# Scores of the first two attention units inside the last projection tile, and spatial output products spread over every second attention unit

## The chip, the cores and the metric

The kernel runs on one core of one Trainium2 chip. The metric is the time of one execution on the device in microseconds (us). TensorE is the matmul engine, VectorE, ScalarE and GpSimd work elementwise, and SyncE (SP) issues most DMAs. Each engine runs its own instructions in the order of the program; between engines only semaphores order the work.

## The reference

A two-layer streaming encoder step, for a prompt of 1024 frames and a sample of 64 frames of a running stream (1088 columns in all, width 1024). Everything is float32.

```
layer 0:  h = rmsnorm(x);  q,k,v,u,g = split(h @ w_in);  u,g = gelu(u), gelu(g)
          att = stick_breaking(q, k, v)      # 8 heads of 64, causal, sample also reads 512 cached rows
          sg  = u * (tril(w_s) @ g + b_s)    # per chunk of 128 frames, 8 groups
          x  += concat(att, sg) @ w_out;     x += swiglu(rmsnorm(x))
layer 1:  x  += glu(gelu(S5(rmsnorm(x))));   x += swiglu(rmsnorm(x));   y = rmsnorm(x)

stick_breaking:  z = (q . k) / 8;  s = softplus(z), 0 above the diagonal
                 w[q,k] = exp(z[q,k] - sum of s[q,k'] over k' >= k);  out = w @ v
```

The outputs are y, the new k and v, the gated g of the sample and the final S5 states.

## The kernel before

Activations lie transposed: features on the 128 partitions, frames along the free axis. Every product of a weight with an activation is done with both operands cut into a high and a low part, as three matmuls (`three`, L255 to L261). ScalarE makes the high part of a weight slab of 128 x 1024 (`slab_hi`, L249), GpSimd the low part (`slab_lo`, L253).

**The projection.** `w_in` is 20 slabs. Tile t (slab t) is multiplied into three chunks of 384, 384 and 320 frames (`pe_single`); each lands in one of the PSUM banks 4 to 7 and is evicted by ScalarE (`in_evict`). After most tiles TensorE transposes a finished tile to token rows (`tok_pe`), ScalarE copies them out of banks 0 to 2 (`tok_act`) and SP stores them (`tok_store`). The tiles of k and q are stored to DRAM in two parts by GpSimd. Beside this VectorE prepares tables for the S5 layer (`prep_dve_block`), which GpSimd stores (`dE`, `dB`, `dC`); the last of these, a `dC`, is made under tile 17 and 18. Tile 19 is the last tile, of v.

**Attention.** A unit is one pair of heads, one block of up to 512 queries (half of the frames) and one block of 128 keys. `units` lists them; the first 16 are half 0: four pairs of heads, each with key blocks of 3, 2, 1, 0, whose query widths are 128, 256, 384 and 512. Scores of a unit are kept in banks 3 and 4, sums in banks 5 and 6, values in bank 7. Step i of the pipeline has TensorE do, in this order (`at_pe`, `at_pe_rest`): the suffix sums of unit i (`tri`, L762), the scores of unit i + 3 (`at_scores`, L750 to L754), the values of unit i - 1 (`at_values`, L774), and, when VectorE has subtracted the sums from the scores (`at_dve_t`, L702), the complement of the sums (`comp`, L762). VectorE copies scores out of PSUM (`at_dve_c`, L711) and forms softplus and its high part for unit i + 2 (`at_dve_s`, L719, L723); ScalarE makes the weights' Exp of unit i and Abs, Exp, Ln for unit i + 3 (`at_act`); GpSimd the low part of softplus for unit i + 2 (`at_pool`, L735). So steps -3, -2 and -1 have only the scores of units 0, 1 and 2 and what follows of them.

The keys and queries of a unit come from DRAM. `kq_first` loads those of pair 0, half 0: six DMAs of 256 KB into `kS` and `qS`, counted on semaphore `k0_in`; SP issues them in its loop over slabs after `xg_free`, which waits until all the stores of tables, k, q and cache rows have landed, because the buffers lie in the same memory. GpSimd's `at_pool_make` waits for the same, then makes the mask, the triangle, its complement and an identity (`at_made`).

**The order of the middle.** The plan of what follows the projection is a list of slots, `SLOTS`. Each engine goes through it in order (`mid_pe`, `mid_act`, `mid_pool`, `mid_dve`, `mid_sp`) and takes from each slot its part: the attention steps under "at", the product groups under "groups", and side work. All of them but TensorE start with `products_done`: all 60 chunks of the projection done. `some_steps()` gives the next step. The kinds of group that matter here are `outS`, the spatial half of the output projection for the frames of half 0: 8 groups, m = 0 to 7, each of 12 matmuls of 512 columns, in PSUM banks 0 to 2 in turn. Their right-hand side is loaded from DRAM (`mst_in`) and cut (`ms_hi`, `ms_lo`, L1189, L1260) in slot 0. VectorE adds each result to `x` (`evict_dve`, L1314), which waits until `x` has been loaded again (`x_load`, 2 MB, semaphore `x_in0`). When a slot has one group and a step, TensorE does the first half of the group, then the complement, then the second half.

In the kernel before, slots 0 to 2 hold steps -3 to -1 (slot 0 also the cut), slot 3 holds groups m = 0 to 3 and no step, slots 4 to 7 hold m = 4 to 7 with steps 0 to 3, and slots 8 to 20 hold steps 4 to 16 alone; from slot 21 on the attention half of the projection (`outA`) goes along.

Of the kernel before, what the change touches and what calls it, by code (L numbers as in the profile page):

```python
# [70 lines left out]
def build(nc, A, O):  # L71
    with ExitStack() as ctx:
# [199 lines left out]

        FIRST = [(t, c) for c in range(NC) for t in range(2)]
        IN_ORDER = FIRST + [(t, c) for t in range(2, IN_TILES) for c in range(NC)]
        IN_NO = {tc: v for v, tc in enumerate(IN_ORDER)}

        def in_done(t):
# [614 lines left out]
        new_slot(at=some_steps())  # L892
        new_slot(at=some_steps())
        ts = [slab(w_out[:, 4:8, 2 * j * P:2 * (j + 1) * P]) for j in range(4)]
        new_slot([group("outS", 0, 0, m, [ts[m // 2]]) for m in range(4)])
        for m in range(4, 8):
            new_slot([group("outS", 0, 0, m, [ts[m // 2]])], at=some_steps())
        while step_no[0] <= NA:
            new_slot(at=some_steps())
# [272 lines left out]

        def mid_act(act):
            products_done(act)
            other_table = True
            for no, S in enumerate(SLOTS):
                if no == FIRST_DENSE:
                    front_done(act)
# [12 lines left out]
                    nc.scalar.preload_act_table_set("natural_log_exp_and_others")  # L1191
                    other_table = False
                for i in S["at"]:
                    at_act(act, i)
                for f in S["prx"]:
                    pre_act(act, f)
                for F in S["sv"]:
# [49 lines left out]
                    out_take(act, tt, 1)  # L1247

        def mid_pool(pool):
            products_done(pool)  # L1250
            pre_zero(pool)
            for no, S in enumerate(SLOTS):
                if no == FIRST_DENSE:
                    front_done(pool)
                for t in S["slabs"]:
                    slab_lo(pool, t)
                for i in S["ms"]:
                    half, cs, src = mst_cut(i)
                    pool.wait_ge(sem("ms_hi"), i + 1)
                    pool.tensor_tensor(hl[half][:, cs], src, hh[half][:, cs].bitcast(F32), ALU.subtract).then_inc(sem("ms_lo"), 1)  # L1260
                for i in S["at"]:
                    at_pool(pool, i)
                for i in S["ys"]:
                    if i % 2 == 0:
                        split_lo(pool, i)
                for g in S["groups"]:
                    if G[g]["kind"] == "up":
                        n, half = G[g]["n"], G[g]["half"]
                        b = ring(G[g]["layer"], half, G[g]["m"])
                        o = G[g]["s"] - HALF[half][0]  # L1270
                        pool.wait_ge(sem("hid_hi"), hid(g) + 1)
                        pool.tensor_tensor(rl[:, b, o:o + n], fb2[:, pair_no[g] % 2, 0:n], rh[:, b, o:o + n].bitcast(F32), ALU.subtract  # L1272
                                           ).then_inc(sem("hid_lo"), 1)
                for e, g, q in S["sq"]:
                    n = G[g]["n"]
                    if SQ[e][1]:
                        a = adds[e]
                        pool.wait_ge(sem("m_sq"), e + 1)
                        if a:
                            pool.wait_ge(sem("m_add"), a)  # L1280
                        pool.tensor_tensor(msum[:, q % 2, 0:n], msum[:, q % 2, 0:n], nsq[:, a % 2, 0:n], ALU.add).then_inc(sem("m_add"), 1)
                for q, f in S["nt"]:
                    k, half, c = NORMS[q]
                    if q in SPLIT_NO:
                        s, n = HCH[half][c]
                        u_ = KD * SPLIT_NO[q] + f
                        o = cols_of(half, f, s, n)
                        pool.wait_ge(sem("m_hi"), u_ + 1)
                        pool.tensor_tensor(hl[half][:, o], nf[:, u_ % 2, 0:n], hh[half][:, o].bitcast(F32), ALU.subtract).then_inc(sem("m_lo"), 1)
# [24 lines left out]
                dve.tensor_tensor(xo, out, xo, ALU.add).then_inc(sem("use_v"), 1)  # L1314

        def mid_dve(dve):
            products_done(dve)
            for no, S in enumerate(SLOTS):
                if no == FIRST_DENSE:
# [11 lines left out]
                for g in gs[0:cut1]:  # L1331
                    evict_dve(dve, g)
                for i in at[-1:]:
                    at_dve_c(dve, i)
                for g in gs[cut1:cut2]:
                    evict_dve(dve, g)
                for i in at[-1:]:
                    at_dve_s(dve, i)
                for f in S["prx"]:
                    pre_dve(dve, f)  # L1340
                for F in S["sc"]:
# [119 lines left out]
        def mid_pe(pe):  # L1461
            pe.wait_ge(sem("at_made"), 4)
            pe.wait_ge(sem("acc_used"), NC * IN_TILES)
            for no, S in enumerate(SLOTS):
                gs, at = S["groups"], S["at"]
                if no == FIRST_DENSE:
                    pe.wait_ge(sem("kv_used"), kv_taken(len(TOKS)))
                for i in at[:-1]:
                    at_pe(pe, i)
                    at_pe_rest(pe, i)  # L1470
                for i in at[-1:]:
                    at_pe(pe, i)
                side = side_pe(pe, S)
                for n, g in enumerate(gs):
                    if n % max(1, len(gs) // 2) == 0:
                        next(side, None)
                    if at and len(gs) == 1:
                        dense_pe(pe, g, lambda: at_pe_rest(pe, at[-1]))
                        continue
                    if at and n == len(gs) // 2:  # L1480
                        at_pe_rest(pe, at[-1])
                    dense_pe(pe, g)
                if at and not gs:
                    at_pe_rest(pe, at[-1])
                for _ in side:
                    pass
                for h in S["os"]:
                    out_sum(pe, h)
                for tt in S["ot"]:
                    out_pe(pe, tt)  # L1490
                for _ in S["fin"]:
                    fin_pe(pe)
# [685 lines left out]
        def _(sp):  # L2178
# [16 lines left out]
            for t in range(4, IN_TILES + 5):  # L2195
                if t < IN_TILES + 4:
                    load_slab(sp, t, in_slab(t) if t < IN_TILES else SRC[t - IN_TILES])
                if t == IN_TILES + 2:
                    xg_free(sp)
                    kq_first(sp)  # L2200
                if t - 4 in TOK_AT:
                    tok_store(sp, TOK_AT.index(t - 4))
                if t == 15 or 17 <= t < 20:
                    cache_load(sp, max(0, t - 16))
            mid_sp(sp, 2)
            sp.wait_ge(sem("y_out0"), 16 * 5)
            sp.wait_ge(sem("y_out1"), 16 * 4)
# [3 lines left out]
        def _(pool):  # L2211
# [35 lines left out]
            for t in range(IN_TILES):  # L2247
# [9 lines left out]
                if t in TOK_AT and TOKS[TOK_AT.index(t)][0] == "c":  # L2257
                    cache_pool(pool, TOK_AT.index(t))
                prep_stores(t, 1)
            at_pool_make(pool)  # L2260
            mid_pool(pool)

        @block.scalar
        def _(act):
# [43 lines left out]
            for t in range(2, IN_TILES):  # L2308
# [11 lines left out]
                    act.wait_ge(sem("mix_f"), NC * (t // 2 - 1))  # L2320
                for c in range(NC):
                    in_evict(act, t, c)
                if t in TOK_AT:
                    tok_act(act, TOK_AT.index(t))
                if 2 <= t <= 8 and t % 2 == 0:
# [45 lines left out]
        def _(pe):  # L2371
# [34 lines left out]
            tok_pe(pe, 0)  # L2406
            for t in range(2, IN_TILES):
                for c in range(NC):
                    pe_single(pe, t, c)
                if t in TOK_AT:  # L2410
                    tok_pe(pe, TOK_AT.index(t))
                if 2 <= t <= 8 and t % 2 == 0:
                    mix_pe(pe, t // 2 - 1)
# [28 lines left out]
```

## Time and profile before

| | |
|---|---|
| median of 3 runs | 2604.73 us (2598.69 to 2604.85) |
| profiled execution | 2603.96 us, span 2602.2 us |
| TensorE busy | 2507.4 us, 15914 matmuls |
| GpSimd, VectorE, ScalarE busy | 1306.8, 1174.0, 925.6 us |
| mean granted clock of TensorE | 0.98 of 2.4 GHz |
| share of the chain that ended last | PE 88%, DVE 4%, POOL 3%, DMA 2% |

The profile is a record of one execution. Its span goes from the first instruction to the last; 1.8 us of the execution's time lie around it. PE is a matmul of TensorE, PEld a load of its weights, DVE is VectorE, ACT ScalarE, POOL GpSimd, SPq the DMA queue of SP. L762 is line 762 of the kernel. A granted clock of 1.00 is 2.4 GHz, one of 0.50 is 1.2 GHz; a value between them is a mean over a stretch that has both.

### The profile page before, as it was taken

The page shows a single profiled execution, that of the slowest core. Times are in us where ns is not written, and L with a number is a line of the kernel's source. Part 1 is how long each engine was busy: PE and PEld are TensorE (multiplying, and loading weights), DVE is VectorE, ACT ScalarE, POOL GpSimd, SP SyncE. Part 2 cuts the span into 40 slices and gives each one's busy share as a digit, 9 for nine tenths or more (in the row PEclk, how much of TensorE's full clock was granted, in tenths as well). Part 3 has the DMA queues.
Part 4 walks back from the last instruction along what each step waited for, and adds up shares of the span by engine and source line. Part 5 has one row for each costly group of instructions (what it writes and reads, how often), then busy time and mean ns, then how long its engine had stood idle before and what let it go on. Part 6 is the DMA issues. An engine that isn't in the chain of part 4 may idle for free.

```text
span 2602.2 us, 39434 instructions
## 1 busy us (share of the span) xinstructions
PE 2507.4 (96%) x15914; PEld 2258.5 (87%) x15914; DVE 1174.0 (45%) x2082; ACT 925.6 (36%) x1334; POOL 1306.8 (50%) x840
## 2 busy tenths in 40 slices
PE   8999989899999999999999998999999989999998
PEld 6999866677778878999999988788888979999998
DVE  6899468655632132443434414435435133233223
ACT  5323467655642332322222423222324234211213
POOL 5465545545446554543444556444445455444444
PEclk9999999899999999999999999999999999999999
DMA  6228872244325544434444332455553223322222
GB/s 190 77 97 324 249 178 71 76 138 119 93 67 182 163 155 131 140 114 137 131 122 138 86 96 72 150 157 151 151 154 100 83 73 101 94 82 82 82 82 70
DMA packets 413732, 322.46 MB, mean 124 GB/s; under 512 B 86560, under 2 KB 370144, under 8 KB 412400
## 3 DMA queue, kind: packets, MB, share of 16 engines
q1 hardware_dynamic: 406464, 292.07, 38.3%
q0 software_dynamic: 5936, 26.69, 2.6%
q8 instruction: 128, 2.10, 0.3%
q10 hardware_dynamic: 1152, 1.18, 0.1%
q14 instruction: 52, 0.43, 0.0%
HBM read 258.78 MB, written 61.10 MB: 123 GB/s over the span
## 4 chain that ended last, share of the span: by engine, by line
PE 88%; DVE 4%; POOL 3%; DMA 2%; issue 1%; ACT 1%; SPq 0%; POOLq 0%; DVEq 0%; ACTq 0%
PE ps L259 26%; PE ps L260 25%; PE ps L261 25%; PE ps L762 3%; PE ps L774 2%; PE ps L1644 1%; PE ps L1640 1%; POOL wlo L253 1%; PE ps L754 1%; PE ps L750 1%; PE ps L1621 1%; DMA mst<-mT 1%; DVE fbuf L345 1%; PE ps L1532 0%; DMA xA<-xs 0%
## 5 line engine op out<-in xcount | busy, mean ns | idle before, releaser
L253 POOL TENSOR_TENSOR wlo<-raw,whi 128x1024 fp32r<-128x1024 f32 x332 | 799.6, 2412 | 700.5 <-ACT whi L249 699.2
L259 PE MATMUL ps<-hB,whi 128*128 128x320 f32 (+1 forms) x1792 | 534.2, 298 | 3.4 <-POOL lB L1811 3.2
L260 PE MATMUL ps<-lB,whi 128*128 128x320 f32 (+1 forms) x1792 | 531.3, 297 | 0.0
L261 PE MATMUL ps<-hB,wlo 128*128 128x320 f32 (+1 forms) x1792 | 531.3, 296 | 0.0
L249 ACT ACTIVATE whi<-raw 128x1024 fp32r<-128x1024 f32 x332 | 346.2, 1052 | 507.0 <-PE ps L261 398.6
L1302 DVE TENSOR_TENSOR fb<-ps,ab 128x512 f32<-128x512 f32 (+2 forms) x156 | 83.6, 536 | 828.2 <-PE ps L261 732.8
L259 PE MATMUL ps<-rh,whi 128*128 128x512 f32 (+2 forms) x1056 | 356.6, 338 | 24.5 <-POOL rl L1272 17.9
L259 PE MATMUL ps<-hA,whi 128*128 128x512 f32 x896 | 358.9, 401 | 7.6 <-DVE xA L1314 3.8
L260 PE MATMUL ps<-lA,whi 128*128 128x512 f32 x896 | 352.3, 393 | 0.0
L261 PE MATMUL ps<-hA,wlo 128*128 128x512 f32 x896 | 351.7, 393 | 0.0
L260 PE MATMUL ps<-rl,whi 128*128 128x512 f32 (+2 forms) x1056 | 349.3, 331 | 0.0
L261 PE MATMUL ps<-rh,wlo 128*128 128x512 f32 (+2 forms) x1056 | 348.8, 330 | 0.0
L259 PEld LDWEIGHTS ps<-hB,whi 128*128 128x128 f32 x1792 | 341.0, 190 | 6.0 <-POOL lB L1811 3.7
L260 PEld LDWEIGHTS ps<-lB,whi 128*128 128x128 f32 x1792 | 341.2, 190 | 0.4 <-issue 0.2
L261 PEld LDWEIGHTS ps<-hB,wlo 128*128 128x128 f32 x1792 | 341.0, 190 | 0.0
L1314 DVE TENSOR_TENSOR xB<-ps,xB 128x256 f32<-128x256 f32 (+1 forms) x368 | 166.9, 457 | 206.5 <-PE ps L261 206.5
L1210 ACT ACTIVATE ab<-ps 128x512 f32<-128x512 f32 (+2 forms) x156 | 73.5, 472 | 512.3 <-PE ps L261 512.3
L259 PEld LDWEIGHTS ps<-rh,whi 128*128 128x128 f32 x1056 | 202.7, 192 | 47.2 <-issue 23.1
L1272 POOL TENSOR_TENSOR rl<-fb,rh 128x512 fp32r<-128x512 f32 (+2 forms) x132 | 136.5, 1034 | 209.1 <-DVE rh L1307 209.1
L259 PEld LDWEIGHTS ps<-hA,whi 128*128 128x128 f32 x896 | 170.1, 190 | 60.3 <-issue 19.2
L261 PEld LDWEIGHTS ps<-rh,wlo 128*128 128x128 f32 x1056 | 202.6, 192 | 14.6
L260 PEld LDWEIGHTS ps<-rl,whi 128*128 128x128 f32 x1056 | 202.8, 192 | 12.8 <-issue 0.2
(318 smaller groups left out, 3842.5 us busy)
## 6 DMA issues: line engine op xcount, KB each, us to landing
raw<-in_ffn_w_gate SPq DMA_DIRECT2D x88, 512.0 KB, 3.9
raw<-in_ffn_w_up SPq DMA_DIRECT2D x88, 512.0 KB, 3.9
raw<-in_ffn_w_down SPq DMA_DIRECT2D x88, 512.0 KB, 3.3
raw<-in_ssm_w_glu SPq DMA_DIRECT2D x32, 512.0 KB, 4.1
raw<-in_ab_w_in SPq DMA_DIRECT2D x20, 512.0 KB, 4.4
raw<-in_ab_w_out SPq DMA_DIRECT2D x16, 512.0 KB, 3.9
bt<-dBT SPq DMA_DIRECT2D x16, 512.0 KB, 5.1
tm<-dT SPq DMA_DIRECT2D x16, 512.0 KB, 4.2
```

The lines of the kernel that those rows point to most:

```text
L249: act.activation(whi[:, slot(t), :], raw[:, t % 2, :], ACT.Copy).then_inc(sem("w_hi"), 1)
L253: pool.tensor_tensor(wlo[:, slot(t), :], raw[:, t % 2, :], whi[:, slot(t), :].bitcast(F32), ALU.subtract).then_inc(sem("w_lo"), 1)
L259: pe.matmul(out, wh, rh, start=first, stop=False)
L260: pe.matmul(out, wh, rl, start=False, stop=False)
L261: return pe.matmul(out, wl, rh, start=False, stop=last)
L345: dve.scalar_tensor_tensor(fbuf[:, e % 4, 0:n], xf, cols[:, f:f + 1], rf, ALU.mult, ALU.mult).then_inc(sem("n_f"), 1)
L762: mm = pe.matmul(out, mat[:], r, start=mat is tri and u["first"] and j == 0, stop=True, skip_group_check=True)
L774: mm = pe.matmul(out, vv[:, u["vb"], 64 * a:64 * a + 64], tz[:, i % 4, a, 0:u["w"]], start=u["first"], stop=True, skip_group_check=True)
L1210: act.activation(ab2[:, h % 2, 0:n], ps[:, G[g]["bank"], 0:n], ACT.Silu if G[g]["kind"] == "gate" else ACT.Sigmoid).then_inc(sem("use_a"), 1)
L1272: pool.tensor_tensor(rl[:, b, o:o + n], fb2[:, pair_no[g] % 2, 0:n], rh[:, b, o:o + n].bitcast(F32), ALU.subtract).then_inc(sem("hid_lo"), 1)
L1302: dve.tensor_tensor(fb2[:, h % 2, 0:n], out, ab2[:, h % 2, 0:n], ALU.mult).then_inc(sem("use_v"), 1)
L1314: dve.tensor_tensor(xo, out, xo, ALU.add).then_inc(sem("use_v"), 1)
```

## The change

- In tile 19 TensorE does the scores of unit 0 ahead of chunk 0 and those of unit 1 ahead of chunk 1 (`EARLY` is the two steps -3 and -2). VectorE and GpSimd take their parts of these steps ahead of `products_done`, ScalarE takes them after its evictions of chunks 0 and 1, with the table of functions loaded there.
- GpSimd's `at_pool_make` is moved from behind its whole loop over tiles to the end of its iteration for tile 18, ahead of the low part of slab 21.
- SP's `xg_free` and `kq_first` are moved from the iteration for slab 22 (behind its load) to the one for slab 21 (behind its load and the token store of that iteration).
- Step 0 gets slot 3 for itself; slot 4 holds groups m = 0 and 1; m = 2 to 7 go with steps 2, 4, 6, 8, 10 and 12, and steps 1, 3, 5, 7, 9, 11 have no group.

```diff
+        EARLY = (-3, -2)
...
         ts = [slab(w_out[:, 4:8, 2 * j * P:2 * (j + 1) * P]) for j in range(4)]
-        new_slot([group("outS", 0, 0, m, [ts[m // 2]]) for m in range(4)])
-        for m in range(4, 8):
+        new_slot(at=some_steps())
+        new_slot([group("outS", 0, 0, m, [ts[m // 2]]) for m in range(2)])
+        for m in range(2, 8):
+            new_slot(at=some_steps())
             new_slot([group("outS", 0, 0, m, [ts[m // 2]])], at=some_steps())
...
         def mid_act(act):
             products_done(act)
-            other_table = True
+            other_table = False
...
                 for i in S["at"]:
-                    at_act(act, i)
+                    if i not in EARLY:
+                        at_act(act, i)
...
         def mid_pool(pool):
+            for i in EARLY:
+                at_pool(pool, i)
             products_done(pool)
...
         def mid_dve(dve):
+            for i in EARLY:
+                at_dve_c(dve, i)
+                at_dve_s(dve, i)
             products_done(dve)
...
                 for i in at[-1:]:
-                    at_pe(pe, i)
+                    if i not in EARLY:
+                        at_pe(pe, i)
...
             for t in range(4, IN_TILES + 5):
                 if t < IN_TILES + 4:
                     load_slab(sp, t, in_slab(t) if t < IN_TILES else SRC[t - IN_TILES])
-                if t == IN_TILES + 2:
-                    xg_free(sp)
-                    kq_first(sp)
                 if t - 4 in TOK_AT:
                     tok_store(sp, TOK_AT.index(t - 4))
                 if t == 15 or 17 <= t < 20:
                     cache_load(sp, max(0, t - 16))
+                if t == IN_TILES + 1:
+                    xg_free(sp)
+                    kq_first(sp)
...
                 prep_stores(t, 1)
-            at_pool_make(pool)
+                if t == IN_TILES - 2:
+                    at_pool_make(pool)
             mid_pool(pool)
...
                 for c in range(NC):
                     in_evict(act, t, c)
+                    if t == IN_TILES - 1 and c < len(EARLY):
+                        if c == 0:
+                            nc.scalar.preload_act_table_set("natural_log_exp_and_others")
+                        at_act(act, EARLY[c])
...
             for t in range(2, IN_TILES):
                 for c in range(NC):
+                    if t == IN_TILES - 1 and c < len(EARLY):
+                        if c == 0:
+                            pe.wait_ge(sem("at_made"), 4)
+                            pe.wait_ge(sem("acc_used"), NC * t)
+                        at_scores(pe, EARLY[c] + LEAD)
                     pe_single(pe, t, c)
```

## Rows read from the trace of the kernel before

**Rows 1.** The page: busy time, share of the span and instructions by engine.
```profile
PE 2507.4 (96%) x15914; PEld 2258.5 (87%) x15914; DVE 1174.0 (45%) x2082; ACT 925.6 (36%) x1334; POOL 1306.8 (50%) x840
```

**Rows 2.** Timeline, TensorE: start us, us, engine line op, operands [idle before, releaser].
```profile
293.03 0.42 PE L259 MATMUL ps<-hhi,whi 128*128 128x384 f32 x1
...
311.68 0.44 PE L750 MATMUL ps<-qS,kS 128*128 128x384 f32 x1 [0.79 <-DVE tz L711]
...
316.88 0.77 PE L259 MATMUL ps<-hA,whi 128*128 128x512 f32 x1 [3.50 <-POOL lA L1260]
...
331.72 0.50 PE L259 MATMUL ps<-hA,whi 128*128 128x512 f32 x1 [3.81 <-DVE xA L1314]
```

**Rows 3.** Windows: busy PE, PEld, DVE, ACT, POOL, then granted clock, DMA, GB/s.
```profile
311.00:313.00 2.00, 1.32 (x6) 1.30 (x6) 0.63 (x1) 0.00 (x0) 1.94 (x1) 0.78 1.04 280
...
321.00:323.00 2.00, 2.00 (x8) 1.59 (x7) 1.50 (x3) 1.97 (x3) 1.09 (x1) 0.66 1.08 246
...
335.00:337.00 2.00, 2.00 (x11) 1.72 (x10) 0.64 (x2) 0.00 (x0) 2.00 (x1) 0.74 0.00 0
```

**Rows 4.** TensorE's timeline: starts of steps 0, 2, 3, 4, 8, 15, 16.
```profile
336.16 0.22 PE L762 MATMUL ps<-sphi,tri 128*128 128x128 f32 x1
...
345.85 0.33 PE L762 MATMUL ps<-sphi,tri 128*128 128x384 f32 x1
...
351.53 0.39 PE L762 MATMUL ps<-sphi,tri 128*128 128x512 f32 x1
...
357.11 0.22 PE L762 MATMUL ps<-sphi,tri 128*128 128x128 f32 x1
...
372.04 0.33 PE L762 MATMUL ps<-sphi,tri 128*128 128x128 f32 x1
...
400.39 0.50 PE L762 MATMUL ps<-sphi,tri 128*128 128x512 f32 x1 [0.61 <-POOL splo L735]
...
403.23 0.33 PE L762 MATMUL ps<-sphi,tri 128*128 128x128 f32 x1
```

**Rows 5.** Windows: steps 4 to 15.
```profile
357.11:403.30 46.19, 38.85 (x206) 27.47 (x204) 35.65 (x49) 34.58 (x51) 20.48 (x13) 0.93 0.58 135
```

**Rows 6.** Timeline, DMA queue of SP.
```profile
290.84 0.37 SPq L242 DMA_DIRECT2D raw<-in_ab_w_out  x1
293.13 0.66 SPq L540 DMA_DIRECT2D kS<-kH  x1
...
296.43 0.61 SPq L546 DMA_DIRECT2D qS<-qH  x1
...
311.25 1.46 SPq L1115 DMA_DIRECT2D mst<-mT  x2
...
317.47 0.61 SPq L546 DMA_DIRECT2D qA<-qH  x1
318.12 0.61 SPq L1127 DMA_DIRECT2D xA<-xs  x1
```

**Rows 7.** Timeline, GpSimd: the last table store, the first and the last constant.
```profile
287.82 0.55 POOL L2155 DMA_DIRECT2D dC<-co  x1 [5.57 <-DVE co L2114]
...
297.94 0.21 POOL L643 MEMSET vv<- 128x128 f32 x1
...
300.44 0.29 POOL L661 CAST dnegr<-esp 128x128 fp32r<-128x128 f32 x1
```

**Rows 8.** Waits of SP, 280 to 320 us: us in total, times, longest.
```profile
SPq L481 <- DMA dC<-co: 1.3, 1, 1.3
```

**Rows 9.** DMA issues, 293 to 302 us: KB each, median us from issue to landing.
```profile
qS<-qH SPq DMA_DIRECT2D x2, 256.0 KB, 5.2
```

**Rows 10.** The same, 311 to 331.5 us.
```profile
mst<-mT SPq DMA_DIRECT2D x2, 256.0 KB, 3.5
...
qA<-qH SPq DMA_DIRECT2D x2, 256.0 KB, 7.3
```

**Rows 11.** Timeline, VectorE: the first evictions into `x`.
```profile
330.97 1.89 DVE L1314 TENSOR_TENSOR xA<-ps,xA 128x512 f32<-128x512 f32 x3 [5.22 <-DMA xA<-xs]
```

More of the change, by code:

```diff
@@ L1261, in mid_pool @@
                 for i in S["at"]:
-                    at_pool(pool, i)
+                    if i not in EARLY:
+                        at_pool(pool, i)
                 for i in S["ys"]:
@@ L1333, in mid_dve @@
                 for i in at[-1:]:
-                    at_dve_c(dve, i)
+                    if i not in EARLY:
+                        at_dve_c(dve, i)
                 for g in gs[cut1:cut2]:
@@ L1337, in mid_dve @@
                 for i in at[-1:]:
-                    at_dve_s(dve, i)
+                    if i not in EARLY:
+                        at_dve_s(dve, i)
                 for f in S["prx"]:
@@ L1471, in mid_pe @@
                 for i in at[-1:]:
-                    at_pe(pe, i)
+                    if i not in EARLY:
+                        at_pe(pe, i)
                 side = side_pe(pe, S)
```

## The prediction

> **What bounds the kernel now.** I read first the page's busy shares: TensorE is busy for 96% of the span, the next engine for half of it [rows 1]. Moving work can only pay where TensorE idles or runs at its lower clock, so I cut out the stretch that the change touches, from the start of the last projection tile (293.03 us) to that of attention unit 16 (403.23 us) [rows 2, 4]; behind it both kernels issue the same work. Three kinds of loss stand there.
> 1. From about 305 to 331.7 us TensorE waits for the last token copies, up to 0.79 us between the first scores, 3.50 us for the low part of the first spatial tile (`ms_lo`), and 3.81 us for `x` to land, which the evictions of the spatial groups need [rows 2].
> 2. Around these waits the granted clock is 1.2 GHz instead of 2.4. The slice 311 to 313 has a mean of 0.78 (0.9 us at half), 321 to 323 has 0.66 (1.4 us at half), 335 to 337 has 0.74 (1.0 us at half) [rows 3]: slow from 312.1 to 322.4, and again until 336.0 us. The engine had been back at dense work for 5.5 us (from 316.88) and 4.3 us (from 331.72) when the clock rose.
> 3. In the attention steps without groups (4 to 15) TensorE waits for the chain of the other engines: from 357.11 to 403.30 us it is busy for 38.85 of 46.19 us [rows 5].
>
> **Part 1: scores of units 0 and 1 inside tile 19.** They take TensorE about 0.6 and 0.8 us (for each of two heads two products and a mask, 0.06 to 0.17 us apart); the work is the same, only its place changes. They now stand ahead of chunks 0 and 1 of tile 19, so TensorE, in order, needs at 293.05 us what it had needed after 308. Two things may be late.
> - The four constants (`at_made`). GpSimd makes them from 297.94 to 300.73 us [rows 7], once `xg_free` holds. Moved ahead of the split of slab 21 they are ready 2.8 us after that point, at about 295.9 us.
> - Keys and queries of unit 0: `kq_first`, six DMAs of 256 KB on semaphore `k0_in`. SP's issues are moved past `load_slab` 22 and `tok_store` 13. But before, SP issued slab 22 at 290.84 and then still waited for `dC` to land [rows 6, 8]; GpSimd issues that store at 287.82, as soon as VectorE has made it [rows 7]. The wait is in `xg_free`, so passing slab 22 brings nothing: the first issue stays at 293.13 us and the last at 296.43 [rows 6]. They land 5.2 us after issue [rows 9], at 301.6 us. TensorE has work until 293.05 and so waits 8.65 us, the semaphore counted. Nothing hides this: behind the first scores stand tile 19, the last tokens and all the rest. Bounds: landing after 3.5 us, as `mst` did, gives 6.9 us; after 7.3 us, as `qA` did, 10.7 [rows 10].
>
> The trace prices these loads by itself: 1.5 MB from first issue to last landing takes 8.5 us [rows 6, 9]. The Trainium skill ("DMA: Bandwidth & Descriptors", section "Anatomy of one DMA — SWDGE (gpsimd) path") fits a DMA by about 2.0 us and its bytes at 436 GB/s. By that the six would end some 5.6 us after the first issue, an estimate, and the sum below would be 3 us smaller. The row is slower, and I go by the row.
>
> After 8.65 us of idling the clock falls, as it did around both waits above. Going by the two rises seen, TensorE runs its first 4.9 us at half: 2.4 us lost. Bounds: 0.5 us (no more than the 1.0 us at half in the slice 335 to 337) and 5.1 (a spell of 10.3 us, as the first). Tile 19 and all that hangs on it end later by 8.65 + 1.4 + 2.4 = 12.45 us.
>
> What is relieved: VectorE's copies, the activations and the table load of units 0 and 1 lie under tile 19. None of them ended a TensorE wait beyond the short ones between the scores.
>
> **Part 2: between tile 19 and `x`.** I count in times of the kernel before, that is, without the 12.45 us; every issue here hangs on the last `acc_ready` and the last token copies, so the frame moves as one. Tokens end at 309.0, then come scores 2 and step 0 as a slot of its own (suffix sums, scores 3, complement), some 4 us with short waits on VectorE. `ms_lo` comes at 316.88 as before, because SP issues `mst` at 311.25, behind the stores of the last tokens [rows 6]. So step 0 comes free inside that wait. Then groups m = 0 and 1 run, slow as before, to 324.8. Step 1's sums, scores 4 (the last `qA` load, issued 317.47, lands at about 325 [rows 6, 10]) and values 0 end at 326.9.
>
> Then the new order bites: VectorE has the evictions of m = 0 and 1 in its queue ahead of step 1, and they wait for `x`, issued 318.12 [rows 6], landed 330.97 [rows 11]. Two evictions and step 1's subtraction, 0.65 us each by the row (1.89 for three) [rows 11], and a semaphore later, at 333.1, TensorE gets to its complement. It waited 6.2 us where it had waited 3.81; behind the evictions VectorE also holds back the copy of scores 4 and the softplus of unit 3. Another slow spell follows, again 2.4 us lost.
> Step 1's rest takes 0.5 us, step 2 with its group 5.68 (345.85 to 351.53 before [rows 4]), so step 3 starts at 333.1 + 0.5 + 5.7 + 2.4 = 341.7. It had started at 351.53: 9.8 us earlier, but with five groups left instead of one.
>
> **Part 3: the spread groups.** A group is 12 matmuls at 0.227 us: 2.73 us. Step 15 without one takes 2.84 us (400.39 to 403.23), steps 4 to 7 14.93, steps 8 to 15 31.19 [rows 4]; with step 3 like step 15, steps 3 to 15 take 48.96 us bare. Five groups (m = 3 to 7) are put among them. One costs 2.73 us if nothing hides it. At the other end all idling of the step is used: a period of four steps is 15.6 us with TensorE busy for 12.95 (38.85 / 3 [rows 5]), or 11.85 at full clock (the mean of 0.93 is 6.5 us at half, 3.2 lost in three periods). Two groups make 17.3 to 18.4 us of pure TensorE work of that, so 0.85 to 1.4 us each. Steps 0 to 3, with four groups, took 20.95 us [rows 4], 5.4 over a bare period, or 1.35 each. I take 1.4, since evictions on VectorE, slabs on ScalarE and their low parts on GpSimd now fall into the same periods; all three idle longer than these take, but sit in the chain. So unit 16 starts at 341.7 + 49.0 + 5 x 1.4 = 397.7 instead of 403.2: 5.5 us gained; 8.3 with 0.85, and 1.1 lost with 2.73.
>
> **Sum.** 12.45 - 5.5 = +6.9 us. The profiled execution took 2603.96 us (span 2602.2); with the sum 2610.9. The median of the runs shown is 0.8 us higher: I say 2611.
>
> **Rivals.**
> - *Forecast, chance 0.46.* TensorE waits for `kq_first`, and spreading returns less than that costs: 2611, own range 2606 to 2612.5.
> - *The slow clock outlasts the wait; 0.30, the slower side.* Place: tile 19. A spell of 10.3 us at 1.2 GHz there, as the first one before, loses 5.1 us instead of 2.4, and one of 15 us 7.5: 2614 to 2616. It decides from 1.8 us of half rate beyond my 4.9, since each us costs half of one and 0.9 us is missing to the bound of 0.3%. For it: that long spell began after waits far shorter than 8.65 us. Against: both rises came at most 5.5 us after dense work resumed. Groups that hide nothing end on the same side: +6.6 us more, 2617.5.
> - *The wait isn't there; 0.14.* If `xg_free` holds well ahead of 293 us and the loads go out behind `tok_store` 12, they land before tile 19; then part 1 costs 1.4 us and the whole is 1.4 - 5.5 = -4.1: 2600 to 2601. Against it stands SP's recorded wait for `dC`, and VectorE's work that feeds `dC` is untouched.
> - *The spreading pays in full; 0.10.* No wait for the loads, groups at 0.85 and no slow spell behind `x` (-2.4): 1.4 - 8.3 - 2.4 = -9.3, so 2595. It needs all my costs to be wrong. Against: the queue order on VectorE is in the code.
>
> **Numbers.** A measurement of this kernel can tell 0.3%, 7.8 us, from no change: 2597 to 2612.5 is "same". The forecast and the third case fall there, less 0.08 for a forecast that close to the bound (the runs shown span 6 us): same 0.52, slower 0.38, faster 0.10. The range is 2600 to 2619: it takes in the slower case with its dearest groups and the third case, and leaves out the fourth.
>
> **What would show it.** Right, if TensorE's first scores idle 7 to 11 us with the `qS` loads as releaser while SP's first `kS` issue lies near 293.1; if the clock is at half in the slices behind; if VectorE's first `xA` eviction still waits for its DMA and the complement behind it ends a TensorE wait of about 6 us; if periods of four steps take 17 to 19 us. Wrong, if `kS` is issued near 285 us, if no TensorE wait over 3 us stands ahead of tile 19, or if steps with a group last 2.7 us more than bare ones.

## The result, and the profile after

The changed kernel is slower: 2614.53 us (median of seven runs, 2609.66 to 2618.5) against 2602.76 us for the kernel before in the same comparison (seven runs, 2598.25 to 2604.85). The ratio is 1.0048, with a 95% interval of 1.0036 to 1.0059. The forecast was 2611 us, 6.9 us more than before; about 12 us came. The profiled execution took 2614.58 us, its span is 2612.8 us: 10.6 us longer than before.

The page of the changed kernel, part 1 (it answers to [rows 1]):

```profile
PE 2508.8 (96%) x15914; PEld 2259.8 (86%) x15914; DVE 1179.2 (45%) x2082; ACT 925.6 (35%) x1334; POOL 1310.7 (50%) x840
```

TensorE has the same 15914 matmuls and is busy for only 1.4 us more. What grew is time in which it waits. Its timeline shows where (start, duration, engine, line, operands, and in brackets the idling before it with its releaser):

```profile
290.90 1.14 PE L381 MATMUL ps<-ident,zst 128*128 128x128 f32 x9
...
300.94 0.45 PE L751 MATMUL ps<-qS,kS 128*128 128x128 f32 x1 [8.89 <-DMA qS<-qH]
...
316.39 1.14 PE L381 MATMUL ps<-ident,zst 128*128 128x128 f32 x9
...
328.30 0.77 PE L259 MATMUL ps<-hA,whi 128*128 128x512 f32 x1 [1.94 <-POOL lA L1266]
...
345.72 0.58 PE L763 MATMUL ps<-sphi,comp 128*128 128x256 f32 x1 [6.00 <-DVE tz L703]
...
353.87 0.39 PE L763 MATMUL ps<-sphi,tri 128*128 128x512 f32 x1
...
356.59 0.33 PE L763 MATMUL ps<-sphi,tri 128*128 128x128 f32 x1
...
370.45 0.44 PE L763 MATMUL ps<-sphi,comp 128*128 128x384 f32 x1 [1.12 <-DVE tz L703]
...
375.37 0.33 PE L763 MATMUL ps<-sphi,tri 128*128 128x128 f32 x1
...
394.15 0.33 PE L763 MATMUL ps<-sphi,tri 128*128 128x128 f32 x1
...
408.54 0.69 PE L763 MATMUL ps<-sphi,comp 128*128 128x384 f32 x1 [2.81 <-DVE tz L703]
...
415.11 0.33 PE L763 MATMUL ps<-sphi,tri 128*128 128x128 f32 x1
```

The first line is the transposes of tokens 13, the last work ahead of tile 19; the third is those of tokens 14, where tile 19 is done. 353.87 is step 3 of attention, 356.59 step 4, 375.37 step 8, 394.15 step 12, 415.11 step 16. To compare kernels I measure from the first of these lines to the last, 124.21 us here. Before, the same stretch ran from 292.13 to 403.23 us [rows 4], 111.10 us, with tile 19 done at 304.97. The 13.1 us between the two fall into three parts, which are those of the prediction:

| part | before | after | difference | forecast |
|---|---|---|---|---|
| 1: tokens 13 to the end of tile 19 | 12.84 | 25.49 | +12.65 | +12.45 |
| 2: end of tile 19 to step 3 | 46.56 | 37.48 | -9.08 | -9.8 |
| 3: step 3 to step 16 | 51.70 | 61.24 | +9.54 | +4.3 |
| sum | 111.10 | 124.21 | +13.1 | +6.9 |

The changed kernel reached the stretch 1.2 us earlier, and what follows it is 1.3 us shorter, so the span grew by 10.6. TensorE does the same there. The windows from step 16 to the end of the span, first of the kernel before, then of the one after (length, busy time of PE, PEld, DVE, ACT and POOL with instructions, granted clock, DMA share, GB/s):

```profile
403.23:2602.20 2198.97, 2135.47 (x13676) 1919.95 (x13674) 868.88 (x1627) 744.54 (x1019) 1090.94 (x635) 0.98 0.38 113
```

```profile
415.11:2612.80 2197.69, 2134.98 (x13676) 1918.90 (x13674) 868.91 (x1627) 744.22 (x1018) 1091.95 (x635) 0.98 0.38 113
```

**Part 1 came out at the forecast's size.** TensorE idles 8.89 us for the queries of unit 0 (8.65 forecast). SP issues `kS` at 291.36 us, 5.51 us behind the store of `dC` at 285.85; before, it was 5.31 us [rows 6, 7]. So the earlier place in SP's program bought nothing. Windows of the changed kernel behind the wait:

```profile
301.00:303.00 2.00, 2.00 (x9) 2.00 (x9) 0.42 (x1) 0.00 (x0) 0.00 (x0) 0.50 1.14 348
303.00:305.00 2.00, 2.00 (x8) 2.00 (x8) 0.00 (x0) 0.00 (x0) 0.00 (x0) 0.50 0.60 213
305.00:307.00 2.00, 2.00 (x12) 2.00 (x11) 0.00 (x0) 0.00 (x0) 0.00 (x0) 0.85 0.00 0
```

The granted clock is 0.50 (1.2 GHz) until about 305.6 us, 4.7 us behind the restart; 4.9 was forecast. The six loads took 9.5 us from first issue to last landing (291.36 to about 300.9), 1.0 us more than the 8.5 of [rows 6, 9]. That the wait is still near 8.65 us is partly luck: TensorE ran out of work 0.7 us behind the first issue (at 292.05 us), where the forecast had it 0.1 us ahead, and the two misses nearly cancel.

The Trainium skill ("DMA: Bandwidth & Descriptors", section "Anatomy of one DMA — SWDGE (gpsimd) path") gives a fit for one DMA on GpSimd's path, and the prediction's estimate of 5.6 us applies it to the six as if they were one; these are issued by SP, and the measured 9.5 us lie well above it.

**Part 2 came out close to the forecast.** `ms_lo` releases the groups 11.91 us behind the end of tile 19, the very distance of before (316.88 - 304.97), so step 0 ran inside that wait and 1.94 us of it are left. The complement of step 1 waits 6.00 us (6.2 forecast). VectorE's timeline after shows why:

```profile
343.79 1.29 DVE L1321 TENSOR_TENSOR xA<-ps,xA 128x512 f32<-128x512 f32 x2 [6.49 <-DMA xA<-xs]
344.99 0.68 DVE L703 TENSOR_TENSOR tz<-tz,ps 128x512 f32<-128x512 f32 x1
```

The two evictions of the groups stand in VectorE's queue ahead of step 1's subtraction (L703) and wait for `x`; TensorE goes on only behind the latter.

**Part 3 is where the forecast failed.** Steps 3 to 15 took 61.24 us, where 56.0 were forecast (48.96 bare and five groups at 1.4). All waits of TensorE from 353 to 416 us that end with a subtraction:

```profile
PE ps L763 <- DVE tz L703: 5.0, 3, 2.8
```

They stand in steps 6, 10 and 14. Each of the three has a stretched instruction at VectorE, and the low part of a weight slab at GpSimd beside it. VectorE and GpSimd, timelines after:

```profile
365.53 1.22 DVE L720 SCALAR_TENSOR_TENSOR esp<-tz,esp 128x1024 f32<-128x1024 f32 x1
366.78 2.76 DVE L724 CAST sphi<-esp 128x1024 fp32r<-128x1024 f32 x1
369.46 0.94 DVE L703 TENSOR_TENSOR tz<-tz,ps 128x768 f32<-128x768 f32 x1
...
384.31 1.22 DVE L720 SCALAR_TENSOR_TENSOR esp<-tz,esp 128x1024 f32<-128x1024 f32 x1
385.56 2.76 DVE L724 CAST sphi<-esp 128x1024 fp32r<-128x1024 f32 x1
...
403.52 3.38 DVE L720 SCALAR_TENSOR_TENSOR esp<-tz,esp 128x1024 f32<-128x1024 f32 x1
406.93 0.69 DVE L724 CAST sphi<-esp 128x1024 fp32r<-128x1024 f32 x1
```

```profile
365.86 3.13 POOL L253 TENSOR_TENSOR wlo<-raw,whi 128x1024 fp32r<-128x1024 f32 x1 [0.91 <-ACT whi L249]
...
384.64 3.13 POOL L253 TENSOR_TENSOR wlo<-raw,whi 128x1024 fp32r<-128x1024 f32 x1 [0.92 <-ACT whi L249]
...
403.42 2.40 POOL L253 TENSOR_TENSOR wlo<-raw,whi 128x1024 fp32r<-128x1024 f32 x1 [0.91 <-ACT whi L249]
```

The low part of a weight slab (L253) runs exactly while VectorE makes the softplus (L720) and its cast (L724) of a 1024-column unit. The cast, 0.69 us at 406.93 with GpSimd done, took 2.76 us at 366.78: it ended 0.55 us behind GpSimd's end at 368.99. The softplus, 1.22 us at 365.53, took 3.38 us at 403.52, begun 0.10 us behind GpSimd's start, and ended 1.08 us behind GpSimd's end. The reverse stands there too: GpSimd's own 2.40 us became 3.13 where the softplus had started first.

VectorE is late by about 2.1 us each time. TensorE's third wait is longer (2.81 us against 1.12) because step 14 has no group; in steps 6 and 10 it does half a group, some 1.7 us, ahead of the complement.

The Trainium skill ("SBUF — State Buffer", section "Who interferes with whom") states that VectorE and GpSimd share a pair of SBUF ports, and that whichever of the two issues first holds it for its whole instruction while the other is blocked. It names as users on VectorE's side the casts that run in a two-port mode, and operations with two inputs in SBUF when the GpSimd operation reads SBUF. The trace agrees in the pairs above: the first cast, the third softplus and the first low part each end within 0.2 us of the other's end plus their own undisturbed time.

At the end of the last of these waits the clock falls as well. Windows after:

```profile
407.00:409.00 2.00, 0.46 (x1) 0.46 (x2) 2.00 (x3) 0.48 (x1) 1.29 (x1) 0.75 0.79 230
...
409.00:411.00 2.00, 2.00 (x6) 1.46 (x6) 1.65 (x3) 1.94 (x4) 1.31 (x2) 0.50 0.98 282
...
413.00:415.00 2.00, 2.00 (x8) 0.81 (x6) 0.46 (x1) 1.06 (x1) 0.00 (x0) 0.54 0.00 0
```

The spell at 1.2 GHz lasts from 408.0 to 414.8 us. TensorE works in it from 408.54 on, so it costs half of 6.3 us, 3.1 us.

A spell of this length is not what such a wait costs each time. In e2, e3, e4 and e5 below the wait in step 14 is 2.69, 2.19, 2.70 and 2.68 us, the granted clock is at half for 3.4 us around or behind its end, and steps 3 to 15 take 59.81, 60.74, 59.36 and 60.16 us instead of 61.24. So 0.5 to 1.9 us of the loss in part 3 are bad luck of this execution or this kernel.

### The profile page after: what moved, and what is told of

The parts are those of the page before. It is cut to its first block, busy times and chain, and to the rows that moved or that the text cites. A ratio compares the mean times of both kernels' runs of the same rounds, so it can differ in the third digit from the quotient of the medians.

```text
span 2612.8 us, 39435 instructions
## 1 busy us (share of the span) xinstructions
PE 2508.8 (96%) x15914; PEld 2259.8 (86%) x15914; DVE 1179.2 (45%) x2082; ACT 925.6 (35%) x1334; POOL 1310.7 (50%) x840
## 4 chain that ended last, share of the span: by engine, by line
PE 87%; DVE 6%; POOL 2%; DMA 2%; issue 2%; ACT 1%; SPq 0%; POOLq 0%; DVEq 0%; ACTq 0%
PE ps L259 26%; PE ps L261 25%; PE ps L260 25%; PE ps L763 3%; PE ps L775 2%; PE ps L1657 1%; PE ps L1653 1%; PE ps L755 1%; PE ps L751 1%; PE ps L1634 1%; POOL wlo L253 1%; DVE fbuf L346 1%; DMA xA<-xs 1%; PE ps L1545 0%; DVE nf L1385 0%
## 5 line engine op out<-in xcount | busy, mean ns | idle before, releaser
L253 POOL TENSOR_TENSOR wlo<-raw,whi 128x1024 fp32r<-128x1024 f32 x332 | 801.4, 2418 | 692.6 <-ACT whi L249 691.2
```

The source lines that it names most:

```text
L253: pool.tensor_tensor(wlo[:, slot(t), :], raw[:, t % 2, :], whi[:, slot(t), :].bitcast(F32), ALU.subtract).then_inc(sem("w_lo"), 1)
```

## The experiments

Ten kernels ran in three comparisons, with medians for the kernel before of 2604.17 us (first four), 2603.13 us (next four) and 2602.2 us (last two). "Stretch" is tokens 13 to step 16, as above.

| kernel | ratio to before, 95% interval | stretch us | against before |
|---|---|---|---|
| before | 1 | 111.10 | |
| after | 1.0048, 1.0036 to 1.0059 | 124.21 | +13.1 |
| e1, early scores alone | 1.0043, 1.0028 to 1.0058 | 125.65 | +14.6 |
| e2, spreading alone | 1.0003, 0.9993 to 1.0013 | 112.15 | +1.1 |
| e3, scores later | 1.0002, 0.9991 to 1.0013 | 112.68 | +1.6 |
| e4, the moves undone | 1.0036, 1.0022 to 1.0050 | 122.84 | +11.7 |
| e5, evictions later | 1.0051, 1.0037 to 1.0064 | 121.27 | +10.2 |
| e6, slabs two steps later | 1.0014, 1.0005 to 1.0023 | 117.56 | +6.5 |
| e7, e3 + e5 + e6 | 0.9954, 0.9941 to 0.9968 | 101.57 | -9.5 |
| e8, scores later still | 0.9953, 0.9941 to 0.9966 | 99.39 | -11.7 |
| e9, later scores, no spreading | 1.0013, 1.0005 to 1.0022 | 115.72 | +4.6 |
| e10, repairs without early scores | 0.9974, 0.9964 to 0.9984 | 105.29 | -5.8 |

**e1: the early scores alone.** The changed kernel with the slots of before.

```diff
-        new_slot(at=some_steps())
-        new_slot([group("outS", 0, 0, m, [ts[m // 2]]) for m in range(2)])
-        for m in range(2, 8):
-            new_slot(at=some_steps())
+        new_slot([group("outS", 0, 0, m, [ts[m // 2]]) for m in range(4)])
+        for m in range(4, 8):
```

> The slots of the kernel before (m = 0 to 3 in one slot, m = 4 to 7 with steps 0 to 3), with the early scores of the change. Theory (two separate costs: the early scores wait for their loads, and the spread groups cost more than they hide): TensorE waits about 8.9 us ahead of tile 19, runs some 5 us at half clock, and tile 19 ends 12.6 us later; the wait for ms_lo and the one for x stay as they were, so nearly all of it reaches the end: +11 to +13 us on the kernel before. Rival (the early scores are nearly neutral, the loss is in the slots): 0 to +4 us.

Measured: 1.0043, some 11 us slower, as expected. The whole loss of the change comes with the early scores. Part 1 takes 27.24 us (291.83 to 319.07), 14.4 more than before, with a wait of 9.71 us for the queries. From there to step 16 it takes 98.41 us, against 98.26 before. One term of the expectation failed: the wait for `ms_lo` did not stay at 3.50 us but took 7.3, because the scores no longer stand in front of it.

**e2: the spreading alone.** The kernel before with the slots of the change.

> The slots of the change (step 0 alone, m = 0 and 1 together, m = 2 to 7 with every second step), with the scores of units 0 and 1 where the kernel before has them. Theory: no wait ahead of tile 19. The softplus of unit 0 is only made behind the cut of the spatial tiles, so step 0 holds up groups 0 and 1 until about 325.5 us, and x has nearly landed when they are done; steps 4 to 15 take 18.8, 18.8 and about 20 us a period as in the changed kernel, against 14.9 to 15.6. Sum: 0 to +4 us on the kernel before. Rival (the slots carry the loss): +8 us or more. Rival (the spread pays when the early scores don't disturb it): -3 us or less.

Measured: no difference (1.0003). Periods of four steps take 18.8 us (346.61, 365.41, 384.26 us), as in the changed kernel, and steps 3 to 15 take 59.81 us, so part 3 is about as dear without any early scores. Step 0 cannot be used as filling here either; its sums wait themselves:

```profile
324.74 0.48 PE L762 MATMUL ps<-sphi,tri 128*128 128x128 f32 x1 [12.46 <-POOL splo L735]
```

**e3: the scores of units 0 and 1 inside tile 19, but later.** Unit 0 ahead of chunk 2, unit 1 behind the last chunk; ScalarE's activations follow.

```diff
-                    if t == IN_TILES - 1 and c < len(EARLY):
-                        if c == 0:
-                            pe.wait_ge(sem("at_made"), 4)
-                            pe.wait_ge(sem("acc_used"), NC * t)
-                        at_scores(pe, EARLY[c] + LEAD)
+                    if t == IN_TILES - 1 and c == 2:
+                        pe.wait_ge(sem("at_made"), 4)
+                        pe.wait_ge(sem("acc_used"), NC * t)
+                        at_scores(pe, 0)
...
+                if t == IN_TILES - 1:
+                    at_scores(pe, 1)
```

> The changed kernel with the scores of unit 0 ahead of chunk 2 of tile 19 (instead of chunk 0) and those of unit 1 behind chunk 2; by then, 301 us, the loads of kS and qS have landed. Theory: the TensorE wait of 8.9 us and the slow clock behind it are gone, all else as in the changed kernel: 9 to 12 us faster than the changed kernel, so within 3 us of the kernel before. Rival (the wait only moves, or the slots carry the loss): 0 to 4 us faster than the changed kernel.

Measured: 1.0002, some 12 us faster than the change, as expected. The stretch from tokens 13 to the end of tile 19 falls from 25.49 to 14.77 us: the two chunks now in front cover the landing. The whole stretch gives back 11.5 of the 13.1 us, 10.7 of them here, which shows that the wait with its slow spell is the price of part 1.

**e4: the two moves in the queues undone.** `xg_free` and `kq_first` stand behind the load of slab 22 again, the constants behind the split of slab 21.

```diff
+                if t == IN_TILES + 2:
+                    xg_free(sp)
+                    kq_first(sp)
...
-                if t == IN_TILES + 1:
-                    xg_free(sp)
-                    kq_first(sp)
...
-                if t == IN_TILES - 2:
-                    at_pool_make(pool)
+            at_pool_make(pool)
```

> The changed kernel with SP's xg_free and kq_first back behind load_slab 22, and GpSimd's constants back behind the low part of slab 21. Theory (the loads are held by the landing of the last dC store, not by their place in SP's queue; the constants are ready before the loads either way): the first kS issue stays within 0.5 us of 8 us behind the dC issue less 2.5, that is some 5.4 us behind it, TensorE's wait stays 8.5 to 9.5 us, and the time is that of the changed kernel within 1.5 us. Rival (passing slab 22 had brought the loads forward): 2 us slower or more.

SP's timeline in e4:

```profile
290.53 0.37 SPq L242 DMA_DIRECT2D raw<-in_ab_w_out  x1
292.80 0.66 SPq L541 DMA_DIRECT2D kS<-kH  x1
```

Here `kS` follows the store of `dC` (287.51 us) by 5.29 us, with the slab's load issued in between; the changed kernel has 5.51. TensorE's wait is 9.26 us. The move buys nothing clear of the spread: the kernels that have it (the change, e1, e5, e6) wait 8.8 to 9.7 us. The interval (1.0022 to 1.0050) overlaps that of the change. That its stretch is 1.4 us shorter comes from part 3 (59.36 us against 61.24), where the slow spell is 3.4 us long and not 6.8.

**e5: the evictions of groups 0 and 1 behind step 1's subtraction.**

```diff
+            held_back = []
...
-                for g in gs[cut2:]:
+                if not at and gs and G[gs[0]]["kind"] == "outS":
+                    held_back = gs
+                    continue
+                for g in held_back + gs[cut2:]:
                     evict_dve(dve, g)
+                held_back = []
```

> The changed kernel with VectorE's evictions of groups m = 0 and 1 queued behind its parts of step 1 instead of ahead of them. Theory (these evictions hold step 1 until x has landed): TensorE's 6.0 us wait ahead of the complement of step 1 goes. But ScalarE has slab 24, whose load lands only behind x, in its queue ahead of step 1's Exp, so the values of unit 1 still wait until about 0.6 us behind the landing of that slab: a wait of some 3 to 4 us stays, and step 3 starts 1.5 to 3 us earlier than in the changed kernel. Rival (it is the landing of x alone and nothing is gained): under 0.5 us. Rival (all 6 us are gained): step 3 starts 5 us earlier or more.

Measured: 1.0051, nothing gained in the time. In the trace step 3 comes 35.82 us behind the end of tile 19 instead of 37.48, 1.7 us earlier, as the expectation had it (1.5 to 3). The wait of 6.00 us is gone from the complement of step 1, and another stands at the values of unit 1, longer than the 3 to 4 us expected. TensorE in e5, and then ScalarE in e5:

```profile
347.10 1.12 PE L775 MATMUL ps<-tz,vv 128*64 128x256 f32 x4 [6.05 <-ACT tz L669]
```

```profile
345.47 1.06 ACT L249 ACTIVATE whi<-raw 128x1024 fp32r<-128x1024 f32 x1 [7.82 <-DMA raw<-in_ab_w_out]
346.43 0.61 ACT L669 ACTIVATE tz<-tz 128x512 f32<-128x512 f32 x1
```

ScalarE's exponentials of unit 1 stand behind the split of slab 24, whose load lands only at about 345.4 us. Two queues had the same fault, an instruction that waits for a late DMA ahead of one in the chain, and the first hid most of the second.

**e6: the splits of slabs 25 to 27 two steps later.** Both ScalarE's and GpSimd's parts move.

```diff
-            if t < NSLAB and (t - 4 < IN_TILES or last_slot[t - 4] < n):
+            if t < NSLAB and (t - 4 < IN_TILES or last_slot[t - 4] < n) and n >= {25: 11, 26: 15, 27: 19}.get(t, 0):
```

> The changed kernel with the cuts of slabs 25, 26 and 27 (ScalarE's high, GpSimd's low part) two slots later, at steps 7, 11 and 15 instead of 5, 9 and 13. Theory (GpSimd's low part of a slab runs beside VectorE's softplus or cast for the widest unit, which then takes up to 2.1 us longer and delays the subtraction that TensorE's complement waits for): VectorE's cast over 1024 columns takes 0.7 us again instead of 2.76, TensorE's waits of 1.12, 1.12 and 2.81 us in steps 6, 10 and 14 go, steps 4 to 15 take 3 to 5 us less, and the kernel is 3 to 6 us faster than the changed one. Rival (the groups are pure TensorE work and cost this anyway): within 1 us.

Measured: 1.0014, some 9 us better than the change by the two ratios, where 3 to 6 were expected. GpSimd, VectorE and the waits of TensorE (355 to 410 us) in e6:

```profile
373.58 2.38 POOL L253 TENSOR_TENSOR wlo<-raw,whi 128x1024 fp32r<-128x1024 f32 x1 [0.70 <-ACT whi L249]
```

```profile
367.02 1.22 DVE L720 SCALAR_TENSOR_TENSOR esp<-tz,esp 128x1024 f32<-128x1024 f32 x1
368.27 0.69 DVE L724 CAST sphi<-esp 128x1024 fp32r<-128x1024 f32 x1
```

```profile
PE ps L763 <- DVE tz L703: 0.7, 1, 0.7
```

The cast is back at 0.69 us, GpSimd's low part at 2.38, and the waits for L703 fall from 5.0 to 0.7 us. Windows of steps 3 to 15, first after, then e6:

```profile
353.87:415.11 61.24, 54.40 (x280) 39.66 (x278) 49.67 (x58) 39.48 (x55) 27.44 (x16) 0.94 0.58 137
```

```profile
355.36:409.10 53.74, 50.85 (x279) 37.81 (x278) 43.40 (x58) 39.47 (x55) 24.27 (x15) 1.00 0.61 144
```

7.5 us less: about 4.0 of idling (6.84 to 2.89) and 3.5 of busy time, the latter mostly because the spell at 1.2 GHz does not come. Against e4 and e5, where that spell was 3.4 us long, it is 5.6 and 6.4 us less. VectorE and GpSimd are busy for 6.3 and 3.2 us less; of that, one of the 16 GpSimd instructions has moved past the end of the window. The expectation had 3 to 5 us for these steps: it had not counted the spell that hung on the third wait.

**e7: e3, e5 and e6 together, slab 24 two steps later too.**

```diff
-            if t < NSLAB and (t - 4 < IN_TILES or last_slot[t - 4] < n):
+            if t < NSLAB and (t - 4 < IN_TILES or last_slot[t - 4] < n) and n >= {24: 7, 25: 11, 26: 15, 27: 19}.get(t, 0):
...
```

> Late scores (ahead of chunk 2 and behind it), evictions of m = 0 and 1 behind step 1, and the cuts of slabs 24 to 27 two slots later (24 at step 3). If the three losses are separate they add up: about 9 us from the loads, 3 to 6 from x (slab 24 no longer stands ahead of step 1's Exp), 3 to 5 from the slabs: unit 16 starts 5 to 8 us earlier than in the kernel before, counted from the token copies ahead of tile 19; the time is 0.2 to 0.4% below the kernel before. Rival (the waits only move to the next late thing): at most 0.1% below it.

Measured: 2590.22 us, ratio 0.9954. This is faster than both kernels, by 12 us against before and some 24 against the change. The busy shares of e7's page, and TensorE's timeline in e7:

```profile
PE 2498.5 (97%) x15914; PEld 2252.3 (87%) x15914; DVE 1170.6 (45%) x2082; ACT 925.7 (36%) x1334; POOL 1307.3 (51%) x840
```

```profile
301.51 0.30 PE L751 MATMUL ps<-qS,kS 128*128 128x128 f32 x1 [0.77 <-DMA qS<-qH]
...
318.76 0.76 PE L259 MATMUL ps<-hA,whi 128*128 128x512 f32 x1 [3.05 <-POOL lA L1266]
...
335.27 0.44 PE L763 MATMUL ps<-sphi,comp 128*128 128x384 f32 x1 [1.99 <-DVE tz L703]
```

Where after had 8.89, 1.94 and 6.00 us, 0.77, 3.05 and 1.99 are left; steps 3 to 15 take 54.00 us (338.82 to 392.82). From the end of tile 19 to step 3 it takes 32.34 us, where e3 has 37.17: with both queues mended 4.8 us come, against 1.7 for VectorE's alone in e5. Unit 16 starts 9.5 us earlier than before, more than the 5 to 8 expected.

**e8: e7 with the scores of unit 1 between the last two tokens' transposes.**

> As the one with all three, and the scores of unit 1 stand between the last two token transposes, where TensorE waits 1.38 us for ScalarE anyway, instead of ahead of both. Theory: the last token copies start 0.7 us earlier and all behind them with them: 0.5 to 1 us faster than the one with all three, which the trace shows and the times hardly. Rival: no change, for the scores delay the second transpose.

Measured: 2590.24 us, the same as e7. Its stretch is 2.2 us shorter, yet the time is not. In its profiled execution the stretch begins 1.8 us later than in e7, and what follows takes 2.7 us longer; neither is touched by this edit.

**e9: the later scores of e3, slots of before.**

> Early scores in their late place (ahead of chunk 2 and behind it) with the slots of the kernel before. Theory (the early scores by themselves free nothing: the wait for ms_lo behind the last tokens ends at its own time and only starts earlier, and tile 19 ends 1.4 us later): TensorE's wait for ms_lo grows from 3.5 to 5 to 7 us, the one for x stays near 3.8, and the kernel is 0 to 2 us slower than the one before. Rival (the early scores pay by themselves once their loads are there): 3 us faster or more.

Measured: 1.0013, 3.4 us slower, where 0 to 2 was expected. In the old order nothing is there to fill what the early scores leave open. TensorE in e9:

```profile
318.85 0.77 PE L259 MATMUL ps<-hA,whi 128*128 128x512 f32 x1 [7.41 <-POOL lA L1264]
...
334.34 0.80 PE L259 MATMUL ps<-hA,whi 128*128 128x512 f32 x1 [5.07 <-DVE xA L1319]
```

The waits of 3.50 and 3.81 us [rows 2] became 7.41 and 5.07: work was taken out from between tile 19 and `ms_lo`, and the chain of DMAs that both waits hang on did not move.

**e10: the kernel before with the new slots, e5 and the slabs of e7, and no early scores.**

> The slots of the change with the evictions of m = 0 and 1 behind step 1 and the cuts of slabs 24 to 27 two slots later, and the scores of units 0 and 1 where the kernel before has them. Theory (the gain of the version with all three is mostly that of the spread groups without the low parts beside VectorE's wide operations; the early scores add what lets step 0 run inside the wait for ms_lo): steps 4 to 15 take 51 us as in the version with slabs two later, the long wait of 12 us ahead of step 0 stays, and unit 16 starts 6 to 9 us earlier than in the kernel before, counted from the token copies ahead of tile 19: 0.2 to 0.35% faster than before, and 2 to 4 us slower than the version with all three. Rival (the early scores carry most of it): within 2 us of the kernel before.

Measured: 0.9974, some 7 us faster than before, as expected, with the wait of 12 us still ahead of step 0. Against e7's 12 us the early scores, once late enough for their loads, are worth about 5 us, where 2 to 4 were expected. That is a difference between two ratios from two comparisons whose intervals touch, and rough.

## Why the prediction came out as it did

The measured 2614.53 us lies in the range of 2600 to 2619, but beyond the bound of 2612.5 that the forecast's own case had, and "slower" had the second chance, 0.38, behind "same". (The forecast's sum with the median's 0.8 us is 2611.7; it says 2611.) The direction and the mechanisms of parts 1 and 2 held. Part 3 missed, and with it a mechanism that the prediction did not have: the stretch grew by 13.1 us, not 6.9. That the time still lies in the range is luck in part, since the range reached up to 2619 for groups that hide nothing or a longer slow clock in tile 19, and the excess came from neither.

- *The wait for the loads:* 8.89 us for 8.65 (two misses of 0.8 and 1.0 us that cancel, above), clock at half for 4.7 us for 4.9, part 1 +12.65 us for +12.45. That passing slab 22 in SP's queue brings nothing held too, in the changed kernel and in e4. e3, which covers the landing, is shown to return it.
- *Step 0 inside the wait for `ms_lo`, and the new wait behind `x`:* 37.48 us from tile 19 to step 3; by the forecast's difference, 36.8. The remedy that follows from it (e5) brought 1.7 of the 6.0 us, and nothing in the time, because ScalarE had its own DMA wait right behind. The prediction had not looked at what is late next.
- *Five spread groups at 1.4 us each: the failed step.* The term measured 61.24 - 48.96 = 12.3 us instead of 7.0. The groups themselves were not dearer. In e6 the same five cost 53.74 - 48.96 = 4.8 us, 0.96 each, near the lower bound of 0.85; that is a net price, for the groups also keep the clock up (1.00 in e6, 0.93 in the bare steps of [rows 5]). The other 7.5 us went with the splits of slabs 25 to 27, which the same slot list puts at steps 5, 9 and 13. The prediction said that slabs and their low parts would fall into these periods and took them as covered by 1.4 us, because the engines idle longer than they take. Their idle time was there; what they cost came from stretching the instructions of VectorE beside them, 0.69 to 2.76 us and 1.22 to 3.38, in the chain, and from the slow spell of 3.1 us behind the last of these waits. Two steps on, the same work leaves one wait of 0.7 us.
- *The rival of the slow clock* named 2614 to 2616 us, where the time lies, but not for its reason: the clock rose 4.7 us behind the restart, as forecast, and the slow spell that it had not foreseen stands 107 us later, at the end of the wait in step 14.
- *The rivals in which the wait isn't there or everything pays* fell with the 8.89 us. Groups that hide nothing, at 2.73 us, fell with e6.

What stays open: why the spell lasted 6.8 us in the change and 3.4 in four other kernels behind nearly the same wait, and what varies behind the stretch, where the profiled executions of the twelve kernels took between 2193.0 us (e2) and 2200.2 (e5). So the 14.6 us of e1's stretch became some 11 us of time, and e5's gain of 2.9 us does not show at all. Differences of a few us in the stretch can be read from the traces alone.

## What to carry to other kernels

Work moved ahead needs its inputs moved ahead too: find the event that releases the load, and put the work so far behind it that other work covers the landing. Work put into the idle time of an engine off the chain is not free when it stretches an instruction of the chain on another engine, as GpSimd's low parts did, so price it by the durations of its neighbours (0.69 us became 2.76) and not by idle time. Instructions that wait for a late DMA belong behind those of the chain in every in-order queue at once; mending VectorE's queue alone gave 1.7 us here, mending ScalarE's too gave 4.8.

## What was not expected of the hardware

A wait of 2.81 us, short as it is, went with a spell of 6.8 us at a granted clock of 0.50, which cost 3.1 us, more than the wait itself. Waits of 2.19 to 2.70 us at the same place in e2 to e5 went with 3.4 us at half, and no such spell stands in these steps of e6, where 0.7 us of the wait are left (granted clock 1.00). And a VectorE instruction that begins 0.10 us behind one of GpSimd's is not slowed in proportion: 1.22 us became 3.38, it ended 1.08 us behind GpSimd's, and GpSimd's kept its 2.40 us.
